# A decoder layer with 32 streamed experts: gather of whole rows, earlier first matmuls, and the last expert combined by column half

**Profiler page.** The page is one execution under the profiler, slowest core; times in us unless marked ns, Lnnn a source line. Parts: engine busy times, 40 slices in busy tenths (PEclk is TensorE's granted clock), DMA queues, the critical chain, the costliest instruction groups (busy, mean ns, idle before and its releaser), DMA issues.

```text
span 1098.8 us, 13386 instructions
## 1 busy us (share of the span) xinstructions
PE 1071.5 (98%) x5506; PEld 491.9 (45%) x5506; DVE 293.1 (27%) x666; ACT 148.8 (14%) x291; POOL 14.6 (1%) x42
## 2 busy tenths in 40 slices
PE   7999999999999999999999999999999999999997
PEld 4554645444444444444444444444444443444332
DVE  1465633222222222222222222222222212222222
ACT  2334321100000000000000000000000000000001
POOL 5000000000000000000000000000000000000000
PEclk9899999999999999999999999999999999999999
DMA  9926436999999999999999999999999999999995
GB/s 317 330 77 266 194 153 247 395 430 427 427 428 429 428 428 428 429 429 428 428 428 429 429 428 428 429 428 429 426 429 429 428 429 428 428 428 429 428 427 246
DMA packets 42646, 425.99 MB, mean 388 GB/s; under 512 B 4772, under 2 KB 9952, under 8 KB 17760
## 3 DMA queue, kind: packets, MB, share of 16 engines
q1 hardware_dynamic: 42000, 424.85, 92.5%
q0 software_dynamic: 608, 0.83, 0.3%
q10 hardware_dynamic: 16, 0.00, 0.0%
HBM read 424.62 MB, written 1.05 MB: 387 GB/s over the span
## 4 chain that ended last, share of the span: by engine, by line
PE 81%; DMA 17%; DVE 1%; issue 0%; ACT 0%; SPq 0%
PE bank L1476 32%; PE bank L1485 18%; DMA stage<-in_w_gate_up 12%; PE bank L1466 10%; PE bank L1137 7%; PE bank L1508 4%; DMA stage<-in_w_down 4%; PE bank L1398 3%; PE bank L1500 2%; PE bank L1493 1%; DMA stage<-in_w_in 1%; PE bank L1153 1%; PE bank L1166 1%; PE bank L1193 1%; PE bank L1176 1%; PE bank L1438 0%
## 5 line engine op out<-in xcount | busy, mean ns | idle before, releaser
L1476 PE MATMUL bank<-stage,xs 128*64 128x512 f32 x2048 | 448.3, 594 | 9.9 <-DMA stage<-in_w_gate_up 8.4
L1476 PEld LDWEIGHTS bank<-stage,xs 128*64 128x64 f32 x2048 | 143.5, 137 | 309.6 <-issue 289.4
L1485 PE MATMUL bank<-stage,actf 128*64 128x512 f32 x1024 | 227.0, 595 | 0.2 <-DMA stage<-in_w_down 0.2
L1050 DVE COPY gu<-bank 128x512 f32<-128x512 f32 x32 | 38.0, 1187 | 404.6 <-PE bank L1476 404.6
L1466 PEld LDWEIGHTS bank<-onehot,xr 128*128 128x128 f32 x1024 | 123.1, 196 | 25.6 <-issue 25.6
L1485 PEld LDWEIGHTS bank<-stage,actf 128*64 128x64 f32 x1024 | 70.6, 137 | 131.4 <-issue 128.2
L1466 PE MATMUL bank<-onehot,xr 128*128 128x64 f32 x1024 | 127.4, 283 | 0.0
L637 ACT COPY gu<-bank 128x512 f32<-128x512 f32 x32 | 37.7, 1179 | 427.5 <-PE bank L1476 427.5
L1137 PE MATMUL bank<-stage,xt 128*128 128x512 f32 (+1 forms) x192 | 82.9, 582 | 1.7 <-DMA stage<-in_w_in 1.7
L1508 PE MATMUL bank<-ys,pgt 64*128 64x512 f32 x256 | 63.6, 615 | 1.0 <-ACT ys L642 1.0
L1073 DVE TENSOR_TENSOR pgr<-iota_f,posm 128x256 f32<-128x256 f32 x32 | 13.6, 426 | 186.3 <-PE bank L1493 186.3
(11 more groups left out here) (292 smaller groups left out, 426.3 us busy)
## 6 DMA issues: line engine op xcount, KB each, us to landing
stage<-in_w_gate_up SPq DMA_DIRECT2D x128, 2048.0 KB, 29.5
stage<-in_w_down SPq DMA_DIRECT2D x62, 2048.0 KB, 29.3
stage<-in_w_in SPq DMA_DIRECT2D x5, 2048.0 KB, 22.5
stage<-in_w_out SPq DMA_DIRECT2D x2, 2048.0 KB, 8.7
stage<-in_w_down SPq DMA_DIRECT2D x4, 1024.0 KB, 42.6
stage<-in_cmp_w_k SPq DMA_DIRECT2D x1, 2048.0 KB, 23.6
stage<-in_cmp_w_v SPq DMA_DIRECT2D x1, 2048.0 KB, 20.6
stage<-in_w_in SPq DMA_DIRECT2D x1, 1120.0 KB, 7.4
```

Of the source, the lines that this page charges most:

```text
L1050: V.tensor_copy(gu[:, 1, :].rearrange("p (i q) -> p q i", i=DN_K), up_banks[1][:].rearrange("p (q i) -> p q i", i=DN_K)).then_inc(s["gu_lo ...
L1476: last = mm(up_banks[a][b * CAP:(b + 1) * CAP, :], xs[:, k, :], w[:, kk, FF * a + 512 * b:FF * a + 512 * (b + 1)], start=k == 0, stop=k == ...
L1485: last = mm(down_bank[b * CAP:(b + 1) * CAP, :], actf[:, kk, j, :], w[:, kk, 512 * b:512 * (b + 1)], start=j == 0 and kk == 0, stop=j == D ...
```

**Starting point.**

| | before |
|---|---|
| median of three runs | 1100.97 us (1100.2 to 1102.13) |
| the profiled execution's own time | 1100.57 us |
| its span | 1098.8 us |
| TensorE (PE) busy | 1071.5 us, 98% |
| VectorE (DVE) / ScalarE (ACT) busy | 293.1 us / 148.8 us |
| read from HBM | 424.62 MB, 387 GB/s over the span |

**Task.**

```python
x = x + jnp.concatenate([nsa_out, gla_out], axis=-1) @ w_out[l]
h2 = rms_norm(x, norm2_g[l])
x = x + moe_ffn(h2, w_router[l], b_router[l], w_gate_up[l], b_gate_up[l], w_down[l], b_down[l])
# moe_ffn: 32 experts, the top 4 of each row with a softmax gate; for the rows of expert e:
hgu = xb @ w_gate_up[e] + b_gate_up[e]            # 1024 -> 2 * 1024
ys = clamped_swiglu(hgu) @ w_down[e] + b_down[e]  # 1024 -> 1024
out = jax.ops.segment_sum(ys[dest] * gate, sorted_tok, num_segments=M)
```

**Patch.**

- The first weight piece comes in two transfers by contraction rows, its 16 extra columns on another queue; the first two projections are run by halves of the contraction. Ten transposes of the identity stand ahead of the first work of TensorE.
- Ahead of the experts, the copies of the residual rows into PSUM are cut into eight of 256 columns and placed at three points; the router's products of the first rows are in two parts. The first gather writes two banks, read one after the other.
- From the second expert on, the gather has the one-hot matrix as stationary operand and gives whole rows (two column halves side by side in one bank); ScalarE copies them out, and four transposes turn them behind the down product.
- The last expert's down weights come in four parts, two column groups by two contraction groups; each column half has its own bank, copy, combine and stores (four stores in all).

```diff
+        def half_columns(rows, half):
+            return rows.rearrange("p (k b n) -> p k b n", k=DN_K, b=2)[:, :, :, S * half:S * (half + 1)]
...
+                if i == 0:
+                    sp.dma_start(dst[:, 0:4, :], src[:, 0:4, :]).then_inc(s["w_low"], 16)
+                    dst, src = dst[:, 4:DK, :], src[:, 4:DK, :]
                 sp.dma_start(dst, src).then_inc(s[f"stage{i % NSLOT}"], 16)
-                if i == 0:
-                    sp.dma_start(front_slot(0)[:, :, 280:280 + RANK], w_in_v[:, :, GLR_AT:GLR_AT + RANK])\
-                        .then_inc(s["glrw"], 16)
...
-            for j in range(DN_PIECES):
-                c = body_piece(0, PIECES) + j
-                i = slot_of(c)
-                sp.wait_ge(s[f"used{i}"], groups * USES + c // NRING)
-                for half in range(2):
-                    part = slice(SLOTW // 2 * half, SLOTW // 2 * (half + 1))
-                    sp.dma_start(place_for(i)[:, part], expert_source(this, UP_PIECES + j)[:, part])\
-                        .then_inc(s[f"tail{2 * j + half}"], 16)
-            for ti in range(NT):
-                sp.wait_ge(s["yout"], ti + 1)
-                sp.wait_ge(s["yout_act"], ti + 1)
-                sp.dma_start(out[0, ti * P:(ti + 1) * P, :], yout[:, ti, :]).then_inc(s["out"], 16)
-            sp.wait_ge(s["out"], 16 * NT)
+            for half in range(2):
+                for j in range(DN_PIECES):
+                    c = body_piece(0, PIECES) + j
+                    i = slot_of(c)
+                    if half == 0:
+                        sp.wait_ge(s[f"used{i}"], groups * USES + c // NRING)
+                    sp.dma_start(half_columns(place_for(i), half), half_columns(expert_source(this, UP_PIECES + j), half))\
+                        .then_inc(s[f"tail{2 * half + j}"], 16)
+            for half in range(2):
+                for ti in range(NT):
+                    sp.wait_ge(s["yout"], half * NT + ti + 1)
+                    sp.wait_ge(s["yout_act"], half * NT + ti + 1)
+                    sp.dma_start(out[0, ti * P:(ti + 1) * P, :].rearrange("p (b n) -> p b n", b=2)[:, :, S * half:S * (half + 1)],
+                                 yout[:, ti, :].rearrange("p (b n) -> p b n", b=2)[:, :, S * half:S * (half + 1)])\
+                        .then_inc(s["out"], 16)
+            sp.wait_ge(s["out"], 16 * 2 * NT)
...
+            act.dma_start(front_slot(0)[:, :, 280:280 + RANK], split_k(w_in[0])[:, :, GLR_AT:GLR_AT + RANK])\
+                .then_inc(s["glrw"], 16)
...
+            def rows_out(n):
+                act.wait_ge(s["xfill"], n + 2)
+                nc.scalar.copy(xg[:], x_bank[:]).then_inc(s["xrows"], 1)
...
+            glu_out(UP_PIECES - 1)
+            rows_out(1)
             act.wait_ge(s["gt_full"], 1)
             nc.scalar.copy(gtt[:], banks[6][:, 0:S]).then_inc(s["gtt"], 1)
-            glu_out(UP_PIECES - 1)
             gate_of(0)
...
-            down_out(body_piece(0, PIECES) + DN_PIECES - 1, groups)
-            for ti in range(NT):
-                act.wait_ge(s["comb"], last_step * NT + (ti + 1))
-                nc.scalar.copy(yout[:, ti, 0:512], banks[2 * ti][:]).then_inc(s["yout_act"], 1)
+            for half in range(2):
+                cols = slice(S * half, S * (half + 1))
+                act.wait_ge(s["down_last"], half + 1)
+                nc.scalar.copy(ys[:, cols], up_banks[half][:, 0:S]).then_inc(s["ys"], 1)
+                for ti in range(NT):
+                    act.wait_ge(s["comb"], last_step * NT + (half * NT + ti + 1))
+                    nc.scalar.copy(yout[:, ti, cols], banks[2 * ti][:, cols]).then_inc(s["yout_act"], 1)
...
-            def rows_in(n, first=False):
-                dve.wait_ge(s["xfill"], n + 1)
-                x_rows = x_bank[:].rearrange("p (k n) -> p k n", k=DK)
-                if first:
-                    V.tensor_tensor(xs[:, 0:4, :], x_rows[:, 0:4, :], bc(gt2[:, DK:DK + 4], CAP), ALU.mult)\
-                        .then_inc(s["xs_first"], 1)
-                    V.tensor_tensor(xs[:, 4:DK, :], x_rows[:, 4:DK, :], bc(gt2[:, DK + 4:2 * DK], CAP), ALU.mult)\
-                        .then_inc(s["xs"], 1)
-                else:
-                    V.tensor_tensor(xs[:], x_rows, bc(gt2[:, DK:2 * DK], CAP), ALU.mult).then_inc(s["xs"], 1)
+            def rows_in(n):
+                dve.wait_ge(s["xturn"], n)
+                V.tensor_tensor(xs[:].rearrange("p (b c) n -> p b c n", b=2),
+                                x_bank[:].rearrange("p (c b n) -> p b c n", c=4, b=2),
+                                bc(gt2[:, DK:2 * DK].rearrange("p (b c) -> p b c", b=2), CAP), ALU.mult)\
+                    .then_inc(s["xs"], 1)
+
+            def first_rows_in():
+                for half, b in enumerate((x_bank, banks[6])):
+                    k = slice(4 * half, 4 * half + 4)
+                    dve.wait_ge(s["xfill"], half + 1)
+                    V.tensor_tensor(xs[:, k, :], b[:].rearrange("p (k n) -> p k n", k=DK)[:, k, :],
+                                    bc(gt2[:, DK + 4 * half:DK + 4 * half + 4], CAP), ALU.mult)\
+                        .then_inc(s["xs" if half else "xs_first"], 1)
...
-            link(V.tensor_scalar(posm[:, :, 0:E], lgm[:, :, 0:E], -1.0, None, ALU.add))
-            one_hot(0)
+            for ti in range(NT):
+                last = V.tensor_scalar(onehot[:, ti, :], iota_f[:], posm[:, ti, 0:1], rs_y[:, ti:ti + 1],
+                                       ALU.is_equal, ALU.mult)
+            last.then_inc(s["onehot"], 1)
...
+            for n in range(10):
+                tp(banks[7][:, 0:P], ident[:], ident[:])
...
-            project(0)
-            project(1)
+            pe.wait_ge(s["glrw"], 16)
+            pe.wait_ge(s["g1t"], 1)
+            for half in range(2):
+                if half:
+                    front_arrived(pe, 0)
+                else:
+                    pe.wait_ge(s["w_low"], 16)
+                for ti in range(NT):
+                    pe.wait_ge(s["xt"], 2 * ti + half + 1)
+                    for k in range(4 * half, 4 * half + 4):
+                        last = mm(banks[PROJ_BANKS[ti]][:, 0:280 + RANK], xt[:, k, ti * P:(ti + 1) * P],
+                                  front_slot(0)[:, k, :], start=k == 0, stop=k == DK - 1)
+                    if half:
+                        last.then_inc(s["proj_full"], 1)
+            pe.wait_ge(s["xt"], 4)
             project(2)
...
-            def keep_rows(ti):
-                for m in range(2):
-                    mm(banks[2 * ti + m][:], ident[:], xr[:, ti, 512 * m:512 * (m + 1)], start=True, stop=True)
+            def keep_rows(first, end):
+                for n in range(first, end):
+                    r, half = n // 2, n % 2
+                    cols = slice(S * half, S * (half + 1))
+                    mm(banks[r][:, cols], ident[:], xr[:, r // 2, 512 * (r % 2) + S * half:512 * (r % 2) + S * (half + 1)],
+                       start=half == 0, stop=True, skip_group_check=True)
...
-            route(0)
+            route(0, 0, 3)
             rows_turned(3)
-            route(1)
+            route(0, 3, DK)
+            route(1, 0, DK)
 
             pe.wait_ge(s["x1"], 4)
-            keep_rows(0)
+            keep_rows(0, 3)
...
             def gather(n):
                 pe.wait_ge(s["onehot"], n + 1)
-                for k in range(DK):
-                    for ti in range(NT):
-                        last = mm(x_bank[:, k * CAP:(k + 1) * CAP], features(ti, k), onehot[:, ti, :],
+                for ti in range(NT):
+                    for b in range(2):
+                        last = mm(x_bank[b * CAP:(b + 1) * CAP, :], onehot[:, ti, :], xr[:, ti, 512 * b:512 * (b + 1)],
                                   start=ti == 0, stop=ti == NT - 1)
                 last.then_inc(s["xfill"], 1)
+
+            def gather_turned(n):
+                pe.wait_ge(s["xrows"], n)
+                cols = xg[:].rearrange("p (j q i) -> p j i q", q=P, i=UP_K)
+                for c in range(4):
+                    last = tp(x_bank[:, c * P:(c + 1) * P], cols[:, c // UP_K, c % UP_K, :], ident[:])
+                last.then_inc(s["xturn"], 1)
...
-            keep_rows(1)
+            keep_rows(3, 5)
             pe.wait_ge(s["x1t"], 4)
-            gather(0)
+            pe.wait_ge(s["onehot"], 1)
+            for k in range(DK):
+                b = x_bank if k < 4 else banks[6]
+                for ti in range(NT):
+                    last = mm(b[:, k * CAP:(k + 1) * CAP], features(ti, k), onehot[:, ti, :],
+                              start=ti == 0, stop=ti == NT - 1)
+                if k % 4 == 3:
+                    last.then_inc(s["xfill"], 1)
             pe.wait_ge(s["xs_first"], 1)
...
             gather(1)
+            keep_rows(5, 8)
             pe.wait_ge(s["gates4"], 1)
...
                     gather(it + 1)
                     down(r, g, it)
+                    gather_turned(it + 1)
```

(96 more changed lines are left out.)

16 lines of the change are left out of this document (7 added, 9 removed).

**Outcome.** The edit hardly moved the run time (-0.4%).

The changed kernel takes 1096.31 us (median of 20 runs, 1092.6 to 1103.76) against 1101.38 us (20 runs, 1098.84 to 1104.54) for the kernel before: a ratio of 0.996, 95% interval 0.9948 to 0.9972. That is 5.1 us less. The profiled execution took 1094.88 us, its span is 1093.1 us; the one before had 1098.8 us.

The account below looks back on a forecast made before the run. The prediction took the expert-weight transfers to bound the kernel from about 220 us on, so only the stream's start and its tail count. Its terms, 2 + 2.5 + 0.5 + 1 + 2.5 = 8.5 us, gave 1092.5 us, range 1088.5 to 1096.

Parts of the forecast that it names:

- the path on which only the stream's start and the work behind its last byte count: Whole kernel: from about 220 us the transfers set the pace, DMA engines 1.01 busy at 429 GB/s from 460 to 1060 us.
- five terms of its sum: First projection 2, kept rows and one-hot 2.5, first rows in halves 0.5, pause 1, end 2.5: 8.5 us less.
- the pause that was to close: Transfers at 210 to 220 us, 0.89 busy: gap closes because the second expert's first piece comes sooner, 1 us.
- the 2.5 us of kept rows and one-hot: Between first kept rows and first gather: fewer kept rows ahead of position sums and gather, shorter first one-hot, 2.5 us less.
- the 2.5 us of the end: After the last byte: first column half stored earlier, last down product, copy and combine halved, 2.5 us less.
- cheaper work on TensorE inside the loop is worth almost nothing: Expert loop: row gather replaces 3.87 us per expert by about 1.3 us, but all weight bytes still come; TensorE waits more.
- the stream's first restart comes 5 us sooner: Start, transfers 0.24 busy at 180 to 190 us: the first expert's first piece is consumed sooner, by 2, 2.5 and 0.5 us.
- 2 by the front: First projection, starting at 9.80 us after a wait for weights: with half of them awaited alone, 2 us less.
- 0.5 by the first rows in two halves: Ahead of the first expert: the first rows are read in two halves from two banks, 0.5 us.
- runs of 1 KB in the last four fetches may take something back: Last four fetches: their 1 KB runs may take back some of the end's 2.5 us; no size given.
- the granted clock might fall in the last expert: Last expert: more waiting lowers the clock, some 25 us of closing TensorE work grows by up to 20, 1112 us; slower 0.03.

**Why the prediction had the path right and its sum too large.**

The main cause of the measured 5.1 us is that the steady stream of expert weights starts sooner. The two other parts of the change do not carry the gain. The row gather alone, put into the kernel before, gave a ratio of 0.9994 (0.9981 to 1.0007), and the new end alone 0.9988 (0.9979 to 0.9998). The changed kernel keeps its gain without the row gather (1096.4 us, ratio 0.9958) and without the new end (1094.0 us, 0.9933, four runs). What is left is the earlier start.

How the start reaches the end, the traces show. From the fetch that waits for the second expert's first piece on, the transfers run without a pause at 428 GB/s, and the end lies 885.7 to 886.2 us behind that fetch in nine of eleven traces of differently changed kernels. In the two profiles this fetch moved from 211.07 to 207.13 us. Executions of kernels with the same start differ, so the pair alone proves little: the fetch that waits for the first expert's first piece went out at 182.65 to 187.63 us in the six traces with the whole start changed, and at 189.36 to 191.57 us in the three with the old one. How the gain divides between the two halves of the start is not shown. With the front alone put back the ratio was 0.9962 (0.9947 to 0.9978), with the entry to the experts alone put back 0.9971 (0.9955 to 0.9987), with the whole change 0.9960 (0.9948 to 0.9972), and no kernel had both halves put back and the rest as changed.

The prediction said 1092.5 us, 8.5 us less than 1101, with a range of 1088.5 to 1096; the median is 1096.3 us. It had the sign, and the path on which only the stream's start and the work behind its last byte count. Of the five terms of its sum one had the wrong sign (the pause that was to close), and two were about twice too large (the 2.5 us of kept rows and one-hot, and the 2.5 us of the end).

- That cheaper work on TensorE inside the loop is worth almost nothing: right. The row gather alone, put into the kernel before, gave a ratio of 0.9994, and the changed kernel without it, in the old order of work, 1096.4 us. Its size was wrong: 1.3 us per expert were estimated for gather and turn, and the trace has 1.89 us for the eight records of 512 columns and 0.75 us for the turn. What it saves turned into waits: TensorE waits 34.5 us for weights instead of 8.6, and 16.6 us for ScalarE's copy of the slot gates, which the new order no longer covers.
- That the stream's first restart comes 5 us sooner (2 by the front, 2.5 by fewer kept rows and a shorter one-hot, 0.5 by the first rows in two halves): the sum came out in the profile, where this fetch went from 189.36 to 184.65 us, 4.7 us, but in part by luck. The first projection starts 1.7 us sooner, and from the first gather to the first expert's up product it is 0.6 us less. From the first kept rows to the gather, where 2.5 us were expected, it is 4.8 instead of 6.0 us, 1.2 less. Another 1.2 us came between the first projection and the kept rows, a stretch that no term named. There the kernel before waits 0.68 us for ScalarE between the router's products and the changed kernel, with these products in two parts, does not; the rest is within what executions differ by.
- That the pause of the transfers at 210 to 220 us closes, 1 us: this step failed, and in its sign. The pause moved to 200 to 210 us and grew (0.82 instead of 0.89 busy): the fetch that waits for the second expert's first piece goes out 22.48 us behind the first one's, where it was 21.71, so 0.8 us were lost. The distance repeats: 22.48 us also with the end or the front put back, 21.72 us with the new end alone in the kernel before. The prediction looked at when the stretch begins and not at what the change puts into it. The kept rows that it took out of the first expert's way now stand in the second's, three matmuls, 1.56 us together. With the entry to the experts as before, and the row gather kept, the distance was 21.28 us, so they cost 1.2 us. The row gather gave 0.4 back: alone in the kernel before it made the 21.71 us 21.27. What else the stretch could have given, a further run shows: the gathered rows are turned behind the gated bias, VectorE's chain begins late, and TensorE waits 1.98 us for it. With the turn ahead of the gated bias, and VectorE's first slot gates ahead of taking these rows, the wait fell to 1.03 us, the fetch went out 21.0 us behind the first one, and the span fell by 0.9 us although that execution's start was 0.4 us later.
- That the new end gains 2.5 us: mis-sized. The new end alone, in the kernel before, gave 0.9988 (0.9979 to 0.9998), 1.3 us. The 6.3 us from the issue of the stores to the end, on which the term stood, were those of one execution whose stores took 4.4 us to land; the same two stores took 2.9 us in three other traces. Against those the new end gains nothing in the trace: 20.2 us from the second last expert's last down piece to the end, and 20.3 us with the old one. The half stores save 0.6 us behind the last combine (3.6 against 4.25 us), and the halved products give it back: from the same piece to the end of the last combine TensorE takes 16.6 us instead of 16.0. Its waits in that stretch are as long as they were, 1.0 us in all; its products and combines, in smaller matmuls, add up to 15.9 instead of 15.2 us.
- That runs of 1 KB in the last four fetches may take something back: they do move slower, at 348 to 350 GB/s where the old pieces moved at 418 to 426. No row shows TensorE waiting for these pieces. The Trainium skill, "DMA: Bandwidth & Descriptors", Specifications, gives 512 bytes as the least transfer for line rate; here 1 KB is over that and still cost 17%, so the measurement decides. The fabric ceiling of 435 GB/s into SBUF that the same table of the Trainium skill gives lies just above the 428 GB/s of the stream.
- That the granted clock might fall in the last expert: not seen. It is 1.00 from 1060 to 1088 us in all eleven profiles.

With the measured sizes the sum is 4.7 us by the start, less 0.8 at the second expert, and 1.3 by the end: 5.2 us, where the medians differ by 5.1. That they meet so closely is luck: the 4.7 us come from one pair of executions, the 1.3 us from a ratio whose interval reaches from 0.2 to 2.3 us, and the runs of low clock, next, raise the changed kernel's median.

One part stays open. Five of the 20 runs of the changed kernel took 1101.4 to 1103.8 us, at mean clocks of 0.987 to 0.991; they push the median up, and the best runs (1092.6 us, mean clock 1.0) lie at the prediction. Over all executions with a listed clock such mean clocks came in 15 of 62 executions with both parts of the start changed, in 1 of 24 with one of them taken back, and in 2 of 104 with neither. So they go with the earlier start, and not with the new end (0 of 12 with it alone) or the row gather (0 of 10 with it alone). The kernels with one part taken back ran on a chip for which no run with both parts is listed, so the count does not say which part brings them. Where in the execution the clock is lost, no trace shows: none of those executions was the profiled one.

**What to carry to other kernels.**

When a stream of weights is saturated to the end, find the transfer from which it runs without a pause, and count from there: what does not move the issue of that transfer, or the work behind its last byte, does not move the end. Look at each pause ahead of that point by itself, at what the change puts into it as well as at when it begins. Before a tail is priced from one profile, see whether the landing of its last stores is the same in another.

**What the runs showed of the hardware.**

The clock at the start differs from execution to execution of nearly the same work, and it moves what comes behind it. The windows of 30 to 40 us, in the changed kernel with the old gather in its old order, whose whole execution had a mean clock of 0.999, and then in the profile of the changed kernel, mean clock 0.995:

```profile
30.00:40.00 10.00, 10.00 (x39) 5.77 (x38) 5.63 (x24) 6.32 (x11) 0.00 (x0) 1.00 1.05 386
```

```profile
30.00:40.00 10.00, 10.00 (x32) 5.89 (x32) 5.27 (x22) 6.32 (x11) 0.00 (x0) 0.66 1.05 386
```

The granted clock is 1.00 in one and 0.66 in the other, a mixture of the two levels. In both TensorE had just done 16 small records of 32 columns and the gate's products. The projection that follows, 16 records of 512 columns, took 7.13 and 9.22 us:

```profile
34.49 7.13 PE L1162 MATMUL bank<-stage,xt 128*128 128x512 f32 x16
```

```profile
35.05 9.22 PE L1161 MATMUL bank<-stage,xt 128*128 128x512 f32 x16
```

That is 2.1 us at two granted clocks for the same work, more than the 1.7 us by which the changed front starts the first projection sooner. It shows behind it: in the first of the two the fetch that waits for the first expert's first piece goes out 2.0 us sooner (182.65 against 184.65 us), though its first projection starts 0.4 us later. A comparison of two single profiles is no finer than that; the distance from the stream's start to the end held within 0.5 us in nine of eleven traces.
